# Input projections in another order, with the memory tokens loaded between them

## The chip, the cores and the metric

The kernel runs on the 8 cores of one Trainium2 chip. Every core runs the same program on its own tokens; they exchange nothing. Five engines of a core matter here: TensorE (PE in the profile, with PEld for its weight loads), VectorE (DVE), ScalarE (ACT), GpSimd (POOL) and SyncE (SP), which only issues loads. ScalarE issues the other DMAs. The metric is the device time in microseconds of the slowest of the eight cores.

## What is computed

One inference step of a decoder layer. All matrices are fp32, the model width is 2048, with 512 prompt tokens and 8 sample tokens.

```python
h = rmsnorm(x);  P = h @ w_in                  # 6400 columns: groups A, B, C, D
# A: short gated conv      y_A = B * conv3(C * H)
# B: retention, 4 heads    C: RWKV-7 recurrence, 8 heads of 64    D: conv31 module
x += concat[y_A, y_B, y_C, y_D] @ w_out
x += CrossAttn(rmsnorm(x), keys/values of rmsnorm(mem))      # 256 memory tokens
x += relu(rmsnorm(x) @ w_up)^2 @ w_down
```

For group C the reference makes the key vectors so (per head of 64):

```python
kk = hs(kc * p['k_k'])
kk = kk / jnp.maximum(jnp.sqrt(jnp.sum(kk * kk, axis=-1, keepdims=True)), 1e-12)
k4 = hs(kc.astype(f32) * (1.0 + (a - 1.0) * p['k_a'].astype(f32)))
```

The decay is `exp(-exp(w))`; the keys and values of the memory are `rmsnorm(mem) @ wk_x` and `@ wv_x`.

## The kernel before

A core holds 520 columns of tokens: 512 of the prompt that end with its own 64, and the 8 samples. The projections are 50 tiles of 128 output columns, in the order of the table `SLOTS`: 8 tiles of group D, 8 of C, 16 of B, and last a list `KA` of 18 tiles: six of group C, ("k", 0) to ("k", 5), and twelve of group A, three for each of four column groups, which I call convolution tiles. Each tile is two units of 512 KB of weights, 8 pieces of 128 rows each. Unit u is loaded by SyncE into one of four places of the ring `raw`.

There are two kinds of tile. A wide one computes all 520 columns: ScalarE makes `hi` from the unit (a rounded copy, `split`), VectorE the remainder `lo` (L371), and TensorE takes three products for each piece and half (L2130). A narrow one (`own_only`) computes the last 128 columns alone, straight from the fp32 unit (L2143), with a copy of x in fp32 that lies in `Y` (`x_own`). The convolution tiles, ("k", 1) and some others are narrow. Results stand in two banks of `gp` by turns and VectorE evicts them (`evict`, L984, L986), so the tile after next waits for the eviction of a tile.

The calls `pe_in(u)`, `act_in(u)` and `dve_in(u)` put the rest of the work behind unit u on each engine by tables of numbers: the token shift of group C (`c_shift`), four products for decay and gate (`c_lora`, L541, at `LORA_AT`), the norms of the keys (`c_square`, `c_norm` L570, `c_root`, `c_unit` L583 to L585, at `SQUARE_AT`, `KEY_UNITS`, `UNIT_AT`), the keys (`c_keys`, L599 to L601) and the scans of the decay (`c_decay`, L590, L592). `c_norm` multiplies the squares with a 128x128 block matrix, so that each of 128 partitions gets the sum of its head.

After the projections `c_pe`, `c_act` and `c_dve` start the recurrence over 8 chunks, with the key and value products of the memory woven in by ticks (`pe_mem`, `act_mem`, `dve_mem`). Ahead of it stands the preparation of the memory: SyncE loads the tokens in eight pieces into four places of 256 KB (`m_stage`, L2089), ScalarE and VectorE make `mh` and `ml` from them (L1135, L1173), TensorE their Gram matrix (L1105), whose diagonal gives the mean squares, and ones times these (L1110) gives them as a row. The state of the recurrence is turned by products with a unit matrix (L1288), after loads by ScalarE of the state (`cs_S`) and of r and v, which group C had stored in DRAM. The first key product (L1078) follows. The space of `m_stage` lies in part in the buffers of the key norms, and `mh` and `ml` lie over `Y`.

The order that SyncE follows at that place is written out:

```python
for n in range(RING):
    load(A["w_k"][n], U_K + n)
sp.wait_ge(S("c_vectors"), GT)
for i in range(PREP):
    if i == 2:
        sp.wait_ge(S("y_moved"), 2)
        ...
    sp.dma_start(m_stage[i % MS], A["mem_t"][:, 2 * i:2 * i + 2, :]).then_inc(S(f"staged{i % MS}"), 16)
for n in range(RING, K_UNITS):
    load(A["w_k"][n], U_K + n)
```

Of the kernel before, what the change touches and what calls it, by code (L numbers as in the profile page):

```python
# [42 lines left out]
KA = [("k", 0), ("k", 1), ("k", 2), ("a", 0), ("k", 3), ("a", 1), ("k", 4), ("k", 5), ("a", 2), ("a", 3)]  # L43
KA = [y for x in KA for y in ([x] if x[0] == "k" else [x + (part,) for part in range(3)])]
# [127 lines left out]
def program(nc, A, O):  # L172
    ctx = ExitStack()
    with ctx:
# [25 lines left out]
        c_rv = sb("c_rv", [P, 2, GT, NS])  # L200
        a_old, a_new = sb("a_old", [P, GT, 2, NS]), sb("a_new", [P, GT, 2 + 2 * NS])
# [79 lines left out]
        def x_own(k):  # L281

            return Y[:, k // 3, P * (k % 3):P * (k % 3) + P] if k < 12 else Y[:, k - 8, LATE0 - P:LATE0]
# [18 lines left out]
        a_up = wk(OFF_Y + 8 * T, GT, 2 + NP)  # L302
# [82 lines left out]
        def target(n):  # L385

            if n < R_S:
                return Y[:, 12 + n // 2, :] if n % 2 else d_sg[:, n // 2, :]
            if R_S <= n < B_S:
                return stg[:, n % 2, :]  # L390
            if B_S <= n < K_S:
                return (b_q, b_k, b_v, b_g)[(n - B_S) % 4]
            if not of_a(n):
                m = KA[n - K_S][1]
                return c_lo[:, m, :] if m < 2 else c_k[:, m - 2, :]
            j, part = a_part(n)
            return Y[:, j, :] if part == 2 else stg[:, part, :]
# [94 lines left out]
        def a_gated(dve, j):  # L492
# [3 lines left out]
            nc.vector.tensor_tensor(a_up[:, j, 2 + LATE0:], x[:, 0:P - NS], y[:, 0:P - NS], ALU.mult).then_inc(S("a_u"), 1)  # L496
            nc.vector.tensor_tensor(a_us[:, j, 2, :], x[:, P - NS:], y[:, P - NS:], ALU.mult).then_inc(S("a_u"), 1)

        def a_taps(dve, lane, j):

            dve.wait_ge(S("states_moved"), 2)
            dve.wait_ge(S("a_u"), 1 + 2 * (j + 1))
            taps = a_stage(j, 0)[:, P - OT:]
            for out, x in ((taps[:, 0:NOWN], lambda k: a_up[:, j, OWN0 + k:NP + k]), (taps[:, NOWN:], lambda k: a_us[:, j, k, :])):
# [5 lines left out]
            nc.vector.tensor_tensor(Y[:, j, own], Y[:, j, own], taps, ALU.mult).then_inc(S("a_done"), 1)  # L510
# [45 lines left out]
        def c_square(dve, lane, j):  # L556

            dve.wait_ge(S("c_shifted"), 8 + 2 + j + 1)
            lane.done(nc.vector.tensor_scalar(c_kk[:, j, :], c_k[:, j, :], pr("k_k", j), None, ALU.mult))
            lane.tell(nc.vector.tensor_tensor(c_norms(j), halves(c_kk[:, j, :]), halves(c_kk[:, j, :]), ALU.mult), S("c_kksq"), j + 1)  # L560

        def c_norm(pe, j):

            pe.wait_ge(S("c_kksq"), j + 1)
            if j < 2:
                pe.wait_ge(S("c_wa"), 2 * GT)
            else:
                pe.wait_ge(S("c_kkn"), j - 1)
            for h, (c0, c1) in enumerate(two_halves):
# [3 lines left out]
        def c_root(act, j):  # L573

            act.wait_ge(S("c_kk2"), j + 1)
            nc.scalar.activation(c_norms(j), mp[:, j % 2 * 2:j % 2 * 2 + 2, 0:H2], ACT.Sqrt).then_inc(S("c_kkn"), 1)

        def c_unit(dve, lane, j, half):

            cs = slice(*two_halves[half])  # L580
            d = c_norms(j)[:, half, :]
            dve.wait_ge(S("c_kkn"), j + 1)
            lane.done(nc.vector.tensor_scalar(d, d, 1e-12, None, ALU.max))  # L583
            lane.done(nc.vector.reciprocal(d, d))
            nc.vector.tensor_tensor(c_kk[:, j, cs], c_kk[:, j, cs], d, ALU.mult).then_inc(S("c_unit"), 1)  # L585

        def c_decay(dve, lane):

            dve.wait_ge(S("c_wa"), 2 * GT)
            lane.done(nc.vector.tensor_scalar(c_ld, c_ld, LD_SCALE, None, ALU.mult))  # L590
            for j in range(GT):
                lane.tell(nc.vector.tensor_tensor_scan(c_ld[:, j, 0:NP], notfirst[:, :], c_ld[:, j, 0:NP], 0.0, ALU.mult, ALU.add),  # L592
                          S("c_decay"), j + 1)

        def c_keys(dve, lane, j):

            d = c_d[:, j % 2, :]
            dve.wait_ge(S("c_unit"), 2 * (j + 1))
            lane.done(nc.vector.tensor_scalar(d, c_a[:, j, :], -1.0, pr("k_a", j), ALU.add, ALU.mult))  # L599
            lane.done(nc.vector.scalar_tensor_tensor(out=c_k[:, j, :], in0=d, scalar=1.0, in1=c_k[:, j, :], op0=ALU.add, op1=ALU.mult))  # L600
# [192 lines left out]
        LORA_AT, KEY_UNITS = (69, 70, 71, 72), (74, 80, 87, 90)  # L793
# [7 lines left out]
        SQUARE_AT, UNIT_AT, KEYS_AT = (70, 78, 86, 88), (76, 76, 84, 84, 89, 90, 92, 94), (86, 86, 91, 96)  # L801

        def pe_in(pe, u):
# [17 lines left out]
            if u in KEY_UNITS:  # L821
                c_norm(pe, KEY_UNITS.index(u))

        def act_in(act, u):
# [22 lines left out]
            if u == 12:  # L847
                act.dma_start(d_old, A["st_d"]).then_inc(S("d_old_loaded"), 16)
                act.dma_start(a_old[:, :, :, :], A["st_a"]).then_inc(S("a_old_loaded"), 16)
# [42 lines left out]
            if u in KEY_UNITS:  # L892
                c_root(act, KEY_UNITS.index(u))
            if u == 86:
                act.wait_ge(S("c_decay"), GT)
                nc.scalar.activation(c_ld[:, :, NP:], c_ld[:, :, NP:], ACT.Exp).then_inc(S("c_sw"), 1)
            if u == 95:
                act.wait_ge(S("c_shifted"), NC_T)
                act.dma_start(O["shift"], c_last[:, :, :]).then_inc(S("mix_stored"), 16)

        def dve_in(dve, lane, u):
# [41 lines left out]
            if u in SQUARE_AT:  # L943
                c_square(dve, lane, SQUARE_AT.index(u))
            if u == 84:
                c_decay(dve, lane)
            for n in range(2 * GT):
                if u == UNIT_AT[n]:
                    c_unit(dve, lane, n // 2, n % 2)
            for j in range(GT):  # L950
                if u == KEYS_AT[j]:
                    c_keys(dve, lane, j)

        def evict(dve, n):
# [27 lines left out]
            if own_only(n):  # L982
                to = a_stage(*a_part(n)) if of_a(n) and a_part(n)[1] < 2 else target(n)[:, late]
# [8 lines left out]
        m_stage = tuple(wk(off + 2 * NM * n, 2, NM) for off in (in0 + 18 * T, OFF_STG + 288) for n in range(2))  # L992
        MS = len(m_stage)
# [3 lines left out]
        W0 = 8 * T  # L997
# [46 lines left out]
        PREP = KT // 2  # L1044
# [12 lines left out]
        def k_bank(t):  # L1057

            return m_bank[(t + 1) % 2][:, 0:NM]
# [5 lines left out]
        def pe_keys(pe, n):  # L1065

            t, k0 = n // 2, n % 2 * UK
            if n == 0:
                pe.wait_ge(S("m_low"), KT)
            if n == 2:  # L1070
                pe.wait_ge(S("mem_root"), 2)
# [26 lines left out]
        def pe_mem(pe, tick):  # L1098

            for i in range(PREP if tick == F_FIRST - 1 else 0):  # L1100
                pe.wait_ge(S(f"staged{i % MS}"), 16 * (i // MS + 2))
                for j in range(2):
                    for b in range(2):
                        rows = m_stage[i % MS][:, j, b * P:(b + 1) * P]
                        last = nc.tensor.matmul(m_bank[b][:, 0:P], rows, rows, start=(i + j == 0), stop=(i == PREP - 1 and j == 1))  # L1105
                last.then_inc(S("gram"), 1)
            for n in units_at(tick):
                if n == 0:
# [1236 lines left out]
```

## Time and profile before

| | us |
|---|---|
| median of 3 runs (1345.91 to 1347.49) | 1346.36 |
| profiled execution | 1340.84 |
| its span, slowest core (core 4) | 1339.1 |
| spans of the eight cores | 1322.0 to 1339.1 |
| PE busy / DVE busy / ACT busy in the span | 1224.7 / 883.0 / 614.7 |

The rows further down are of core 4. A window gives the busy time of each engine in a stretch, the granted clock of TensorE as a share of its full speed, and the share of time in which the DMA engines were busy. In the timeline one row stands for several like instructions, with their count behind the x; a matmul of fp32 has two records. The chain of waits is followed back from the last instruction.

### The profile page before, as it was taken

The numbers are of one execution on the slowest core, as the hardware profiler recorded it, in microseconds if no ns is written. First come the engines' busy times: TensorE is split into PE (matmuls) and PEld (weight loads), VectorE is DVE, ScalarE is ACT, GpSimd is POOL, SyncE is SP. The second block draws the span as 40 slices with busy tenths as digits, with TensorE's granted clock in tenths as the row PEclk, the third lists the DMA queues.
The fourth block names the chain that finished last, engine by engine and source line by source line (L and its number), as shares of the span: only waits on it lengthen the run. The fifth ranks groups of instructions, "written<-read, shape, count | busy, mean of one in ns | idle before, by whom it ended". The sixth has DMA issues, their size and how long they took to land.

```text
span 1339.1 us, 23089 instructions; the slowest of 8 cores (1322.0 to 1339.1 us)
## 1 busy us (share of the span) xinstructions
PE 1224.7 (91%) x9380; PEld 927.2 (69%) x9380; DVE 883.0 (66%) x1446; ACT 614.7 (46%) x771; POOL 3.1 (0%) x10
## 2 busy tenths in 40 slices
PE   6998999899995999999999858889999999999997
PEld 6998999898994999987876434435555555445544
DVE  4794334343595666655666755549899888877876
ACT  4502112223103333333334645447788677666765
POOL 0000000000000000000000000000000000000000
PEclk9998999899997999999999989999999999999999
DMA  9838344524637553434458899759999999999996
GB/s 274 261 112 246 119 142 132 156 92 148 200 108 191 178 159 119 148 122 139 139 146 294 224 335 330 251 170 299 335 335 331 328 334 335 331 331 338 332 331 230
DMA packets 102522, 305.57 MB, mean 228 GB/s; under 512 B 13192, under 2 KB 30088, under 8 KB 101772
## 3 DMA queue, kind: packets, MB, share of 16 engines
q1 hardware_dynamic: 80656, 277.61, 64.1%
q10 hardware_dynamic: 21760, 26.48, 6.6%
q8 instruction: 74, 1.21, 0.4%
q14 instruction: 32, 0.26, 0.1%
HBM read 294.72 MB, written 9.33 MB: 227 GB/s over the span
## 4 chain that ended last, share of the span: by engine, by line
PE 53%; DMA 29%; DVE 9%; ACT 4%; issue 2%; SPq 1%; ACTq 0%; DVEq 0%
DMA work<-in_w_down 12%; PE gp L1832 11%; PE gp L2130 11%; DMA raw<-in_w_in 6%; DVE lo L371 5%; PE gp L2143 5%; PE mp L1095 4%; DMA work<-in_w_up 4%; PE mp L1078 4%; PE gp L1078 4%; PE gp L1095 3%; ACT hi L2036 3%; DMA raw<-in_w_up 3%; DMA raw<-in_w_q 2%; PE mp L1311 2%
## 5 line engine op out<-in xcount | busy, mean ns | idle before, releaser
L2036 ACT ACTIVATE hi<-raw 128x1024 fp32r<-128x1024 f32 x214 | 225.7, 1057 | 389.4 <-DMA raw<-in_w_in 117.5
L371 DVE TENSOR_TENSOR lo<-work,hi 128x1024 fp32r<-128x1024 f32 x236 | 285.9, 1223 | 88.1 <-ACT hi L2036 83.8
L371 DVE TENSOR_TENSOR lo<-raw,hi 128x1024 fp32r<-128x1024 f32 x214 | 259.6, 1220 | 74.0 <-ACT hi L2036 72.6
L2036 ACT ACTIVATE hi<-work 128x1024 fp32r<-128x1024 f32 x236 | 249.0, 1061 | 103.2 <-DMA work<-in_w_down 37.7
L1832 PE MATMUL gp<-hi,own_parts 128*65 128x512 f32 x832 | 266.7, 402 | 15.5 <-DVE lo L371 11.1
L2130 PE MATMUL gp<-x_parts,hi 128*128 128x260 f32 x1088 | 203.6, 289 | 6.4 <-DVE lo L371 6.4
L2130 PEld LDWEIGHTS gp<-x_parts,hi 128*128 128x128 f32 x1088 | 172.2, 193 | 7.7 <-issue 5.6
L1832 PEld LDWEIGHTS gp<-hi,own_parts 128*65 128x65 f32 x832 | 109.2, 138 | 98.5 <-issue 19.5
L1832 PE MATMUL gp<-hi,hidden_parts 128*65 128x512 f32 x512 | 163.1, 400 | 13.0 <-DVE lo L371 12.5
L1832 PE MATMUL gp<-lo,own_parts 128*65 128x512 f32 x416 | 165.6, 398 | 0.0
L2130 PE MATMUL gp<-x_parts,lo 128*128 128x260 f32 x544 | 156.1, 287 | 0.0
L1832 PEld LDWEIGHTS gp<-hi,hidden_parts 128*65 128x65 f32 x512 | 66.0, 136 | 73.6 <-DVE lo L371 32.1
L2143 PE MATMUL gp<-work,raw 128*128 128x128 f32 x864 | 107.5, 284 | 4.2 <-DMA raw<-in_w_in 4.2
L2143 PEld LDWEIGHTS gp<-work,raw 128*128 128x128 f32 x864 | 103.1, 198 | 6.5 <-DMA raw<-in_w_in 3.7
L2130 PEld LDWEIGHTS gp<-x_parts,lo 128*128 128x128 f32 x544 | 104.9, 193 | 0.0
L1832 PE MATMUL gp<-lo,hidden_parts 128*65 128x512 f32 x256 | 101.4, 396 | 0.0
L1832 PEld LDWEIGHTS gp<-lo,own_parts 128*65 128x65 f32 x416 | 57.3, 138 | 41.0 <-issue 2.0
L1832 PEld LDWEIGHTS gp<-lo,hidden_parts 128*65 128x65 f32 x256 | 34.9, 136 | 24.8 <-issue 0.4
L986 DVE TENSOR_TENSOR work<-gp,work 128x520 f32<-128x520 f32 x17 | 11.9, 698 | 50.5 <-PE gp L2130 50.4
L2143 PE MATMUL gp<-work,raw_first 128*128 128x128 f32 x192 | 28.7, 299 | 12.1 <-DMA raw_first<-in_w_in 12.1
L1078 PE MATMUL gp<-mh,hi 128*128 128x256 f32 x128 | 37.4, 292 | 0.0
L1078 PE MATMUL mp<-mh,hi 128*128 128x256 f32 x128 | 37.4, 292 | 0.0
(360 smaller groups left out, 1555.7 us busy)
## 6 DMA issues: line engine op xcount, KB each, us to landing
raw<-in_w_in SPq DMA_DIRECT2D x88, 512.0 KB, 5.3
work<-in_w_up SPq DMA_DIRECT2D x86, 512.0 KB, 13.0
work<-in_w_down SPq DMA_DIRECT2D x86, 512.0 KB, 16.4
raw<-in_w_up SPq DMA_DIRECT2D x42, 512.0 KB, 14.2
raw<-in_w_down SPq DMA_DIRECT2D x42, 512.0 KB, 16.5
raw<-in_w_k SPq DMA_DIRECT2D x32, 512.0 KB, 4.3
raw<-in_w_v SPq DMA_DIRECT2D x32, 512.0 KB, 3.7
work<-in_w_out SPq DMA_DIRECT2D x22, 512.0 KB, 7.3
```

The costliest lines, as they stand in the source:

```text
L371: nc.vector.tensor_tensor(lo[:, u % RING, :], raw_slot(u), hi[:, u % RING, :].bitcast(F32), ALU.subtract).then_inc(lo_made, 1)
L986: nc.vector.tensor_tensor(halves(target(n)), gphalf(n % 2), halves(rstdx[:, :]), ALU.mult).then_inc(evac, 1)
L1078: last = nc.tensor.matmul(k_bank(t), x[:, s, w], y[:, k, :], start=a, stop=b)
L1095: last = nc.tensor.matmul(m_bank[m], x[:, k, rows], y[:, s, w], start=a, stop=b)
L1311: last = nc.tensor.matmul(w_banks[z][r, bk, c:c + CH], a[r, p, :], b[r, p, :], start=start, stop=stop)
L1832: last = nc.tensor.matmul(bank, x[:, k, :], y[:, s, w], start=a, stop=b)
L2036: nc.scalar.activation(hi[:, u % RING, :], raw_slot(u), ACT.Copy).then_inc(hi_ready, 1)
L2130: last = nc.tensor.matmul(gp[:, par, h, 0:c1 - c0], w, m[:, c0:c1], start=a, stop=b)
L2143: last = nc.tensor.matmul(gp[:, par, 1, 0:P], raw_slot(u + q)[:, kt * P:(kt + 1) * P], x_own(k), start=(k == 0), stop=(k == KT - 1))
```

## The change

The tiles of the list `KA` come in another order: the six of group C first, then the twelve convolution tiles. When the wide tiles are done, the first half of x's space is free. The memory tokens go there whole (`m_raw`, four loads of 512 KB that SyncE issues between the units 81 to 88), and so do the reloads of r and v, the fp32 copy of x that the narrow tiles read (`x_own_two`, from tile 41 on) and the results of the convolution. Splitting the tokens, their Gram matrix and mean squares move from the stretch after the projections to places between the convolution tiles (`m_high`, `m_low`, `m_gram`, `m_total`). The parts of y go to `ym` by ScalarE, earlier.

The norms of the keys become rows: the product of the squares with 32 columns of the block matrix leaves the sums of tile j in partitions 32j to 32j+31, ScalarE takes one root and VectorE one reciprocal for all four tiles, and a product with 32 rows of `pick` spreads them back (`c_back`). ScalarE takes the squares and the factor 1 + (a-1) k_a (`c_less`). The scale of the decay moves into the exponentials.

On SyncE, from the end of the projection weights on; `raw` is the ring of weight units, `work<-in_mem_t` a load of memory tokens. Before:

```order
L2058 DMA raw<-in_w_in 128x1024 x79
L2058 DMA raw<-in_w_k 128x1024 x4
L2089 DMA work<-in_mem_t 128x512 x8
L2058 DMA raw<-in_w_k 128x1024 x28
L2058 DMA raw<-in_w_v 128x1024 x32
```

After (three more token loads, with two units behind each, stand ahead of these rows):

```order
L2104 DMA raw<-in_w_in 128x1024 x2
L2123 DMA work<-in_mem_t 128x1024
L2104 DMA raw<-in_w_in 128x1024 x12
L2104 DMA raw<-in_w_k 128x1024 x32
L2104 DMA raw<-in_w_v 128x1024 x32
```

The token loads stand between the last twenty units of the projections, and the key weights follow without a break.

On TensorE, at the end of the projections; L570 is the last norm product, L2143 a piece of a narrow tile, L1279 the spread of the decay, L1288 the turn of the state, L1105 the Gram matrix. Before (30 more rows of L1105 follow, then L1110 and the first key product):

```order
L570 MATMUL mp<-work,blk 128x260 x2
L2143 MATMUL gp<-work,raw 128x128 x72
L1279 MATMUL mp<-eye,work 64x64 x8
L1288 MATMUL gp<-eye,work 64x64 x8
L1105 MATMUL mp<-work 128x128
L1105 MATMUL gp<-work 128x128
```

After; L2183 is now a piece of a narrow tile, L824 the Gram matrix, L830 the sum over partitions, L1333 the spread, L1178 the first key product. Ahead of these rows seven more groups of L824 stand behind a unit each, and before them the four `c_back`:

```order
L824 MATMUL mp<-work 128x128 x4
L2183 MATMUL gp<-work,raw 128x128 x16
L830 MATMUL mp<-own_sum,ones 128x256
L2183 MATMUL gp<-work,raw 128x128 x32
L1333 MATMUL mp<-eye,work 64x64 x8
L1178 MATMUL mp<-mh,hi 128x256
```

The Gram matrix stands between the convolution tiles, and the first key product comes right after the spread; the turn of the state comes two key units later.

The diff, cut:

```diff
-KA = [("k", 0), ("k", 1), ("k", 2), ("a", 0), ("k", 3), ("a", 1), ("k", 4), ("k", 5), ("a", 2), ("a", 3)]
-KA = [y for x in KA for y in ([x] if x[0] == "k" else [x + (part,) for part in range(3)])]
+KA = [("k", m) for m in range(6)] + [("a", j, part) for j in range(4) for part in range(3)]
...
+        FULL_END, MOVED_AT = 2 * (K_S + 6), K_S + 6 + 3
+        W0 = 8 * T
+        m_raw = wk(W0, KT, NM)
+        x_own_two = (wk(W0 + 5376, 4, 3 * P), wk(W0 + 7424, 4, P))
...
+        def c_square(act, j):
+            act.wait_ge(S("c_shifted"), 8 + 2 + j + 1)
+            nc.scalar.activation(c_kk[:, j, :], c_k[:, j, :], ACT.Copy, scale=pr("k_k", j)).then_inc(S("c_kksq"), 1)
+            nc.scalar.activation(c_norms(j), halves(c_k[:, j, :]), ACT.Square, scale=pr("k_k", j)).then_inc(S("c_kksq"), 1)
         def c_norm(pe, j):
...
-                last = nc.tensor.matmul(mp[:, j % 2 * 2 + h, 0:H2], blk[:, :], c_norms(j)[:, h, :], start=True, stop=True)
+                last = nc.tensor.matmul(mp[rows, h, 0:H2], blk[:, 48:80], c_norms(j)[:, h, :], start=True, stop=True)
+        def c_invert(dve, lane):
+            dve.wait_ge(S("c_kkn"), 1)
+            lane.done(nc.vector.tensor_scalar(c_inv, c_inv, 1e-12, None, ALU.max))
+            nc.vector.reciprocal(c_inv, c_inv).then_inc(S("c_unit"), 1)
+        def c_back(pe, j):
+            pe.wait_ge(S("c_unit"), 1 if j < 2 else j)
+            rows = slice(32 * j, 32 * j + 32)
+            for h in range(2):
+                last = nc.tensor.matmul(mp[:, j % 2 * 2 + h, 0:H2], pick[rows, :], c_inv[rows, h, :], start=True, stop=True)
+            last.then_inc(S("c_kk2"), 1)
...
         def c_keys(dve, lane, j):
+            dve.wait_ge(S("c_kk2"), GT + j + 1)
+            nc.vector.tensor_tensor(halves(c_kk[:, j, :]), halves(c_kk[:, j, :]), mp[:, j % 2 * 2:j % 2 * 2 + 2, 0:H2], ALU.mult).then_inc(S("c_unit"), 1)
+            dve.wait_ge(S("c_less"), 1 + j + 1)
+            lane.done(nc.vector.tensor_tensor(c_k[:, j, :], c_k[:, j, :], c_d[:, j % 2, :], ALU.mult))
...
+        def m_gram(pe, k0):
+            if k0 == 0:
+                pe.wait_ge(S("c_unit"), 1 + GT)
+            for k in range(k0, k0 + 2):
+                if k % 4 == 0:
+                    pe.wait_ge(S(f"staged{k // 4}"), 32)
+                for b in range(2):
+                    rows = m_raw[:, k, b * P:(b + 1) * P]
+                    last = nc.tensor.matmul(mp[:, 2 + b, 0:P], rows, rows, start=(k == 0), stop=(k == KT - 1))
...
-        LORA_AT, KEY_UNITS = (69, 70, 71, 72), (74, 80, 87, 90)
+        LORA_AT, NORM_AT, BACK_AT = (69, 70, 71, 72), (74, 75, 77, 79), (82, 83, 84, 85)
+        GRAM_AT, MOVE_AT, HIGH_AT, LOW_AT = 86, 77, 84, 86
...
+            if u == MOVE_AT:
+                act.wait_ge(unit_done, FULL_END)
+                for one, two in zip(x_own_at, x_own_two):
+                    nc.scalar.activation(two, one, ACT.Copy).then_inc(S("x_own"), 1)
...
+                act.dma_start(cs_S, A["st_wkv"]).then_inc(S("c_st_loaded"), 16)
...
+                act.dma_start(c_r, pt[:, 0:GT, mine1]).then_inc(S("c_again"), 16)
+                act.dma_start(c_v, pt[:, 8:8 + GT, :]).then_inc(S("c_again"), 16)
...
             spread(0, c_ld)
+            pe_mem(pe, F_FIRST)
             pe.wait_ge(S("c_st_loaded"), 16)
...
-            pe_mem(pe, F_FIRST - 1)
-            pe_mem(pe, F_FIRST)
...
+                if n in M_AT:
+                    if n == M_AT[0]:
+                        sp.wait_ge(unit_done, FULL_END)
+                    c = M_AT.index(n)
+                    sp.dma_start(m_raw[:, 4 * c:4 * c + 4, :], A["mem_t"][:, 4 * c:4 * c + 4, :]).then_inc(S(f"staged{c}"), 16)
```

## Rows read from the trace of the kernel before

**Rows 1.** windows; us, PE, PEld, DVE, ACT, POOL busy (instructions), PEclk, DMA share, GB/s.

```profile
20.00:40.00 20.00, 16.45 (x127) 15.86 (x126) 12.51 (x29) 12.79 (x27) 0.00 (x0) 0.91 1.00 321
384.40:407.90 23.50, 22.90 (x197) 22.32 (x195) 20.09 (x40) 1.95 (x3) 0.00 (x0) 1.00 0.73 223
407.90:438.85 30.95, 13.83 (x99) 12.98 (x99) 16.11 (x40) 10.57 (x21) 0.37 (x2) 0.72 0.80 190
438.85:712.00 273.15, 273.15 (x3621) 240.01 (x3620) 170.23 (x319) 98.37 (x148) 0.00 (x0) 1.00 0.46 146
1029.00:1314.00 285.00, 266.89 (x1130) 146.91 (x1128) 230.55 (x206) 199.42 (x206) 0.00 (x0) 0.99 1.00 333
```

**Rows 2.** chain of waits; start us, us, what.

```profile
333.65 11.47 PE gp L2130 x96
...
408.02 9.32 DMA raw<-in_w_k
420.25 8.88 DMA work<-in_mem_t
```

**Rows 3.** timeline of PE; start us, us, engine, line, operation, tiles, count, idle before.

```profile
314.94 1.15 PE L541 MATMUL mp<-work 64*128 64x260 f32 x8
...
319.08 2.05 PE L2143 MATMUL gp<-work,raw 128*128 128x128 f32 x16
321.07 1.15 PE L541 MATMUL mp<-work 64*128 64x260 f32 x8
...
358.93 0.77 PE L2130 MATMUL gp<-x_parts,hi 128*128 128x260 f32 x2 [2.21 <-DVE lo L371]
...
359.71 0.64 PE L2130 MATMUL gp<-x_parts,hi 128*128 128x260 f32 x2
...
360.36 0.64 PE L2130 MATMUL gp<-x_parts,hi 128*128 128x260 f32 x2
...
384.41 5.52 PE L2143 MATMUL gp<-work,raw 128*128 128x128 f32 x48
389.76 1.04 PE L570 MATMUL mp<-work,blk 128*128 128x260 f32 x4
390.64 9.09 PE L2143 MATMUL gp<-work,raw 128*128 128x128 f32 x80
...
419.54 1.12 PE L1288 MATMUL gp<-eye,work 64*64 64x64 f32 x16 [10.94 <-DMA work<-in_st_wkv]
...
436.51 0.39 PE L1105 MATMUL gp<-work 128*128 128x128 f32 x2
436.74 0.39 PE L1105 MATMUL mp<-work 128*128 128x128 f32 x2
...
438.85 0.47 PE L1078 MATMUL gp<-mh,hi 128*128 128x256 f32 x1
```

**Rows 4.** timeline of SP, the stretch of the token loads.

```profile
408.39 24.97 SPq L2089 DMA_DIRECT2D work<-in_mem_t  x8
```

**Rows 5.** timeline of DVE, one half of a key norm.

```profile
372.03 1.78 DVE L584 RECIPROCAL work<-work 128x260 f32<-128x260 f32 x1
```

**Rows 6.** DMA at 20 to 45 us; issues at 330 to 440 us.

```profile
DMA packets 2849, 8.05 MB, mean 322 GB/s; under 512 B 226, under 2 KB 1303, under 8 KB 2845
...
raw<-in_w_in SPq DMA_DIRECT2D x21, 512.0 KB, 5.0
raw<-in_w_k SPq DMA_DIRECT2D x8, 512.0 KB, 6.7
work<-in_mem_t SPq DMA_DIRECT2D x8, 256.0 KB, 8.1
```

**Rows 7.** the page's groups of instructions: busy us, mean ns, idle before.

```profile
L2036 ACT ACTIVATE hi<-raw 128x1024 fp32r<-128x1024 f32 x214 | 225.7, 1057 | 389.4 <-DMA raw<-in_w_in 117.5
...
L371 DVE TENSOR_TENSOR lo<-raw,hi 128x1024 fp32r<-128x1024 f32 x214 | 259.6, 1220 | 74.0 <-ACT hi L2036 72.6
...
L986 DVE TENSOR_TENSOR work<-gp,work 128x520 f32<-128x520 f32 x17 | 11.9, 698 | 50.5 <-PE gp L2130 50.4
```

More of the change, by code:

```diff
@@ L587, in c_decay, with c_root @@
[L587 to L593, printed above, removed]
-        def c_keys(dve, lane, j):
[L597 to L600, printed above, removed]
+        def c_root(act):
+            act.wait_ge(S("c_kk2"), GT)
+            nc.scalar.activation(c_inv, mp[:, 0:2, 0:H2], ACT.Sqrt).then_inc(S("c_kkn"), 1)
@@ new lines, in c_invert @@
+        def c_invert(dve, lane):
[4 more added lines that the diff above has]
+            pe.wait_ge(S("c_unit"), 1 if j < 2 else j)
+            rows = slice(32 * j, 32 * j + 32)
+            for h in range(2):
+                last = nc.tensor.matmul(mp[:, j % 2 * 2 + h, 0:H2], pick[rows, :], c_inv[rows, h, :], start=True, stop=True)
+            last.then_inc(S("c_kk2"), 1)
@@ new lines, in c_less, with c_decay @@
+        def c_less(act, j):
+            if j == 0:
+                act.wait_ge(S("c_shifted"), NC_T)
+                act.wait_ge(S("c_less"), 1)
+            if j >= 2:
+                act.wait_ge(S("c_vectors"), j - 1)
+            nc.scalar.activation(c_d[:, j % 2, :], c_a[:, j, :], ACT.Identity, scale=pr("k_a", j), bias=less[:, j:j + 1]).then_inc(S("c_less"), 1)
+        def c_decay(dve, lane, j):
+            if j == 0:
+                dve.wait_ge(S("c_wa"), 2 * GT)
+            lane.tell(nc.vector.tensor_tensor_scan(c_ld[:, j, 0:NP], notfirst[:, :], c_ld[:, j, 0:NP], 0.0, ALU.mult, ALU.add),
+                      S("c_decay"), j + 1)
@@ L942, in dve_in @@
                 b_dve(dve, lane, h, step)
[L943 to L952, printed above, removed]
+            if u in DECAY_AT:
+                c_decay(dve, lane, DECAY_AT.index(u))
+            if u == 68:
+                a0, _ = PRM["k_a"]
+                for n in range(2):
+                    lane.done(nc.vector.tensor_reduce(pick[:, 64 * n:64 * n + 1], ident[:, 16 * n:P:32], AX, ALU.add))
+                    lane.done(nc.vector.tensor_copy(pick[:, 64 * n + 1:64 * n + 64], pick[:, 64 * n:64 * n + 1].broadcast_to([P, 63])))
+                nc.vector.tensor_scalar(less[:, :], prm[:, a0:a0 + GT], -1.0, 1.0, ALU.mult, ALU.add).then_inc(S("c_less"), 1)
+            if u == 80:
+                c_invert(dve, lane)
+            if u in KEYS_AT:
+                c_keys(dve, lane, KEYS_AT.index(u))
+            if LOW_AT <= u < LOW_AT + KT // 2:
+                m_low(dve, 2 * (u - LOW_AT))
+            if u == 94:
+                dve.wait_ge(S("gram"), KT // 2)
+                for b in range(2):
+                    lane.done(nc.vector.tensor_tensor(own_sum[:, b, :], mp[:, 2 + b, 0:P], ident[:, :], ALU.mult))
+                nc.vector.tensor_reduce(mem_rs[:, :], own_sum[:, :, :], AX, ALU.add).then_inc(S("mem_ms"), 1)
+            if u == 96:
+                dve.wait_ge(S("mem_root"), 2)
+                nc.vector.reciprocal(m_row, m_row).then_inc(S("mem_scales"), 1)
+                nc.vector.reciprocal(mem_rs[:, :], mem_rs[:, :]).then_inc(S("mem_scales"), 1)
         def evict(dve, n):
@@ L982, in evict @@
             if own_only(n):
-                to = a_stage(*a_part(n)) if of_a(n) and a_part(n)[1] < 2 else target(n)[:, late]
+                to = target(n)[:, late] if not of_a(n) else a_out[:, a_part(n)[0], :] if a_part(n)[1] == 2 else a_stage(*a_part(n))
                 nc.vector.tensor_tensor(to, gp[:, n % 2, 1, 0:P], rstdx[:, late], ALU.mult).then_inc(evac, 1)
@@ L1098, in pe_mem @@
         def pe_mem(pe, tick):
[L1100 to L1106, printed above, removed]
             for n in units_at(tick):
-                if n == 0:
-                    pe.wait_ge(S("mem_ms"), 1)
-                    nc.tensor.matmul(m_bank[0][:, 0:NM], ones[:, :], m_row, start=True, stop=True).then_inc(S("mem_sums"), 1)
                 if n >= F_UNITS:
```

189 lines of the change are left out of this document (81 added, 108 removed).

## The prediction

> **What bounds the kernel now.** Read the windows first: from 438.85 to 712.00 us TensorE is busy 273.15 of 273.15 us, and from 1029 to 1314 us the DMA share is 1.00 at 333 GB/s [rows 1]. Between them, and for most of the time before, one of these two is the limit. The exception is 407.90 to 438.85: 30.95 us with 13.83 us of TensorE at a granted clock of 0.72 [rows 1]. The chain of waits says what happens there: 9.32 us for the first key weights and 8.88 us, the longest of several, for memory tokens [rows 2]; the first key product starts at 438.85 [rows 3]. SyncE says why: its eight token loads take from 408.39 to 433.36, since each waits for a place in `m_stage` [rows 4]. The weights for the keys had been asked for already; what is late is the tokens, which had no space while the projections ran.
>
> Just ahead, from 384.40 to 407.90, TensorE is busy 22.90 of 23.50 us at clock 1.00 while DMA is at 0.73 [rows 1]. So the convolution tiles as they stand are nearly hidden under DMA prefetch, and the recurrence tiles, whose 11.47 us each is TensorE's alone [rows 2], give DMA slack. The change takes these apart: wide tiles first, where DMA idles, and the twelve narrow ones in a row, with the token loads between them.
>
> **The change part by part.** Both programs are the same on TensorE up to the end of the third recurrence tile (the second wide one). The first of the four decay products follows; it starts at 314.94 and takes 1.15 us [rows 3], so I count from its end, about 316.0. I sum TensorE's work from there to the first key product, which now is at 438.85 [rows 3].
>
> *Moved wide tiles.* Three remain, 11.5 us each [rows 2]: 34.5. Three decay products of 1.15 us stand between their halves; the narrow unit after one takes 1.99 us from start to start (319.08 to 321.07) instead of 1.78 (a third of 384.41 to 389.76) [rows 3], so I add 0.2 to each: 4.0. Their weights are prefetched: ring slots are freed while the preceding wide product runs.
>
> *Moved convolution tiles.* 24 units of 16 records at 1.79 us (five took 9.09 with their tail, three took 5.35) [rows 3]: 42.9.
>
> *Key norms as rows.* Per tile there were one product (389.76 to 390.64, 0.88 us [rows 3]) and two reciprocals of 1.78 us on VectorE [rows 5]. Now there are two small products per tile, eight in all, of two matmuls each over 260 columns. The trace has none with 32 rows or columns; I take 0.88 plus the 0.2 of a switch, about 1.0 each, so 8.0 (bounds 0.5 and 1.3: 4 and 10.4). VectorE does the reciprocal once, on 520 columns, 3.5 us by twice the row, instead of eight halves, 14.2. ScalarE takes the squares and the factors; it is idle most of this stretch (1.95 us busy of 23.50 [rows 1]), which hides them and the new copies of x and y. The folded decay scale saves VectorE one step and costs nothing.
>
> *Memory tokens.* The Gram matrix is 64 records at 0.225 us per pair when warm (436.51 to 436.74) [rows 3]: 7.2 us, now between the units, and 0.4 for the sum over partitions. Then 0.7 for the first spread. The four loads wait for nothing that SyncE isn't already past: the unit ahead of them waits for a later product.
>
> Sum: 34.5 + 4.0 + 42.9 + 8.0 + 7.2 + 0.4 + 0.7 = 97.7, so 413.7 with no wait.
>
> *Waits that the change adds.* (a) DMA. The first four narrow units are in the ring by the time the wide tiles end (near 355). From about 358 the queue owes, up to the unit that TensorE wants near 375 (the ninth): five units, two token loads of 0.52 MB and the reloads of r and v with their states, 1.3 MB, which have moved here too: 5.0 MB, at 322 GB/s (the opening stretch with a full queue [rows 6]) 15.5 us, and some 2 us to land (5.0 us for a weight unit now [rows 6], less two units of 1.6 us ahead of it): about 375.7, so a stall near 1 us; the following ones come in time. (b) VectorE. The Gram product needs the banks of the last key tile, and VectorE comes to that only after one reciprocal, three key steps (three operations of 0.70 us each [rows 7]) and the first part of the fourth, evictions and taps; queued behind these on VectorE are evictions, on which TensorE's tile after next waits. By adding these up I get 383.8 against 382.8 on TensorE: 1 us. (c) The sum over partitions waits about 0.4 us for VectorE's diagonal. (d) One fall of the clock: after an idle of 2.21 us the wide product at 358.93 ran five triples of records at 0.65 us (360.36 less 359.71) instead of 0.36 (11.47/32), 1.4 us lost [rows 2, 3]. I count one. Together 3.8: first key product at 417.5.
>
> (e) The first key weights. Their load can now be issued only when a late narrow unit is done, near 409.5; landing about 3.3 us later, as the queue is no longer full (an estimate between the 2 us above and the 5.0 of a weight unit; bounds 2 and the 6.7 of the key weights now [rows 6]), and 1.06 and 1.22 us for the split [rows 7]: 415.1, under the end of the projections; at the upper bound it adds about 3 us. Now these splits lie in the wait for tokens.
>
> *After the first key.* The turn of the state, 1.12 us at 419.54 [rows 3], lay in the wait; it now stands behind two key units, and VectorE reaches its first step about 1 us late, having the last taps and splits in front. That gives back 2 us.
>
> Net: 438.85 - 417.5 - 2 = 19.4 us. From there on every load waits for splits or products in the program, none for a clock on the wall, so the rest shifts as a block; the recurrence's own work is unchanged. The profiled execution took 1340.84 us for a span of 1339.1 (the table of times), 0.4% under the median of 1346.36; 19.4 us off the median gives **1327**.
>
> **The rivals.**
> *A: the narrow stretch becomes a wait for DMA.* If landings are those of the busy queue now, 6.7 and 8.1 us [rows 6], a ring of four gives a unit every (7.4 + 1.8 + 0.2)/4 = 2.35 us instead of 1.79; 12 units are not covered by prefetch or by Gram products, so 6.7 us, and (e) at its upper bound 3.4: 10 us, **1337**. For it: tokens and reloads fall into the same 20 us. Against it: the whole stretch owes some 14.4 MB in 55 us, 262 GB/s, below 322. The Trainium skill, "DMA: Bandwidth & Descriptors", section Issuing engines are not separate DMA queues, says that transfers started on different engines run on the same DMA engines and interleave; by that ScalarE's reloads delay the weights, as this rival has it.
>
> *B: slower, TensorE runs the stretch at the lower clock.* If the short stalls between narrow units keep the clock at 1.2 GHz, work of 58 us (from the norms on) takes 1.8 times as long (triples of 0.65 against 0.36 [rows 3]): 46 us more, **1373**. It decides from the point where 19.4/46, 42% of the stretch, is at the lower clock. Against it: in the opening 20 to 40 us, narrow units at DMA share 1.00, the clock was 0.91, and 1.00 at 384 to 408 [rows 1]. [...]
>
> *C: the shift is absorbed* because the recurrence waits for something other than its start: **1346**. Against it: TensorE has no idle time from 438.85 to 712 [rows 1], and nothing there was waiting for an earlier event.
>
> *D: everything hides.* No stall, no clock fall, row products at 0.5 us, no late VectorE: 413.7 less 4, 29 us gained: **1317**.
>
> **How the numbers follow.** Forecast 0.63 (14 to 25 us gained), A 0.20, D 0.07, C 0.05, B 0.05. Two programs of this kernel can be told apart from about 0.2%, 2.7 us. Faster: forecast, A and D, 0.90; within 0.2%: 0.05; slower: 0.05. The range takes the forecast, A and D, 1317 to 1338, and leaves B and C out.
>
> **What would show it.** In the changed profile: no wait on memory tokens over 2 us in the chain; three wide tiles in a row with no idle; the convolution units at 1.8 to 2.8 us each with the Gram products between them; granted clock near 1.00 there; first key product near 417.5, 21 us earlier; and the steps behind it in the same distances as now, about 2 us longer once. Wrong would be narrow units 2.4 us apart (A), a clock under 0.8 in the stretch (B), or a first key early with the first w_out unit not earlier (C).

## The result, and the profile of the changed kernel

| | before | changed |
|---|---|---|
| median, us (20 runs each, side by side) | 1347.06 | 1336.87 |
| ratio, 95% interval | | 0.993 [0.9906, 0.9954] |
| profiled execution, us | 1340.84 | 1338.71 |
| its span, slowest core | 1339.1 (core 4) | 1336.9 (core 2) |

The changed kernel is faster by 0.7%, some 9.4 us. The forecast was 19.4: right in sign, twice too large in size, and the time lies in the range because rival A was in it. One thing is needed to read single times: in either kernel the two cores of a pair (0-1, 2-3, 4-5, 6-7) sometimes run a whole execution at a mean clock of 0.96 instead of 0.98 and end 11 to 15 us later (16 of 76 pairs here; cores 2 and 3 in the changed kernel's profile). That blurs every median, so I compare below the stretch that the change touches, on all eight cores: from the start of the first decay product to the start of the second spread (that of the keys, behind two or three key units).

First the chain of waits of the changed kernel's slowest core, core 2 (start us, us, what):

```profile
342.41 11.70 PE gp L2168 x96
365.85 11.07 DMA raw<-in_w_in
424.64 9.27 DMA raw<-in_w_k
```

The memory tokens, 8.88 us in [rows 2], are gone from it. In their place stands a wait for projection weights inside the narrow stretch, which the forecast priced at 1 us. TensorE's timeline shows it at over 3 us on one core of each pair and at 1.4 us or less on the other. Core 1 (start us, us, engine line operation tiles xcount [idle before <-releaser]):

```profile
304.70 1.15 PE L547 MATMUL mp<-work 64*128 64x260 f32 x8
...
350.31 1.06 PE L578 MATMUL mp<-work,blk 128*32 128x260 f32 x4
351.31 3.84 PE L2183 MATMUL gp<-work,raw 128*128 128x128 f32 x32
356.07 3.84 PE L2183 MATMUL gp<-work,raw 128*128 128x128 f32 x32
360.89 2.02 PE L2183 MATMUL gp<-work,raw 128*128 128x128 f32 x16 [0.98 <-DVE work L1087]
362.84 1.14 PE L597 MATMUL mp<-work 32*128 32x260 f32 x4
363.91 2.05 PE L2183 MATMUL gp<-work,raw 128*128 128x128 f32 x16
365.89 1.14 PE L597 MATMUL mp<-work 32*128 32x260 f32 x4
...
375.59 1.16 PE L824 MATMUL mp<-work 128*128 128x128 f32 x8 [0.48 <-DVE work L619]
376.59 1.95 PE L2183 MATMUL gp<-work,raw 128*128 128x128 f32 x16
378.37 1.06 PE L824 MATMUL mp<-work 128*128 128x128 f32 x8
...
399.36 7.33 PE L2183 MATMUL gp<-work,raw 128*128 128x128 f32 x64
406.61 0.68 PE L1333 MATMUL mp<-eye,work 64*64 64x64 f32 x16
408.26 0.39 PE L1178 MATMUL mp<-mh,hi 128*128 128x256 f32 x1 [0.97 <-DVE lo L378]
...
416.24 0.68 PE L1333 MATMUL mp<-eye,work 64*64 64x64 f32 x16 [1.35 <-DVE work L1481]
```

This core came to its first spread when the forecast said: 101.9 us after the first decay product (forecast 416.8 less 314.94, 101.9), and the cores 1, 3, 5 and 7 after 101.6 to 102.3. Its partner, core 0:

```profile
311.72 1.15 PE L547 MATMUL mp<-work 64*128 64x260 f32 x8
...
363.09 2.05 PE L2183 MATMUL gp<-work,raw 128*128 128x128 f32 x16
368.10 2.48 PE L2183 MATMUL gp<-work,raw 128*128 128x128 f32 x16 [2.95 <-DMA raw<-in_w_in]
370.88 3.02 PE L2183 MATMUL gp<-work,raw 128*128 128x128 f32 x16 [0.30 <-DMA raw<-in_w_in]
373.83 1.14 PE L597 MATMUL mp<-work 32*128 32x260 f32 x4
...
417.58 0.68 PE L1333 MATMUL mp<-eye,work 64*64 64x64 f32 x16
420.94 0.58 PE L1178 MATMUL mp<-mh,hi 128*128 128x256 f32 x1 [2.68 <-DVE lo L378]
...
430.46 0.68 PE L1333 MATMUL mp<-eye,work 64*64 64x64 f32 x16 [1.50 <-DVE work L1481]
```

The sixth and seventh narrow units wait 3.25 us for their weights and then run in 2.48 and 3.02 us instead of 2.05, since the clock fell after the idle time: 4.6 us. The first key then comes 3.36 us behind the spread instead of 1.65, and behind that longer wait the clock falls again. Core 0 in the first key products:

```profile
421.00:424.00 3.00, 3.00 (x14) 3.00 (x15) 1.16 (x3) 1.19 (x2) 0.37 (x2) 0.50 1.04 337
```

The granted clock is 0.50, and the first two key units, up to the turn, take 7.3 us where core 1 needs 5.95 at clock 1.00. Core 1 needs 111.5 us for the whole stretch, core 0 118.7; before, 129.5 on the mean of the eight. Of the 7.2 us between the two, 4.0 arise ahead of the first spread and 3.2 behind it. Who held the weights up is told by the issues of core 0 (SyncE's queue, then ScalarE's):

```profile
355.65 2.11 SPq L2104 DMA_DIRECT2D raw<-in_w_in  x2
357.81 0.63 SPq L2123 DMA_DIRECT2D work<-in_mem_t  x1
360.41 2.12 SPq L2104 DMA_DIRECT2D raw<-in_w_in  x2
...
355.34 0.34 ACTq L968 DMA_DIRECT2D work<-in_st_wkv  x1
355.77 0.39 ACTq L971 DMA_DIRECT2D work<-proj_scratch  x1
356.19 0.53 ACTq L972 DMA_DIRECT2D work<-proj_scratch  x1
```

and by the windows of cores 1 and 0 (stretch, its length, busy time of PE, PEld, DVE, ACT, POOL with counts, granted clock, DMA share, GB/s); the first of each core is the stretch from 46 to 54 us behind its first decay product:

```profile
core 1: us, PE busy (x) PEld busy (x) DVE busy (x) ACT busy (x) POOL busy (x), PEclk, DMA share, GB/s
350.70:358.70 8.00, 8.00 (x63) 6.75 (x61) 3.81 (x7) 5.14 (x9) 0.00 (x0) 1.00 1.01 378
...
core 0: us, PE busy (x) PEld busy (x) DVE busy (x) ACT busy (x) POOL busy (x), PEclk, DMA share, GB/s
357.72:365.72 8.00, 7.43 (x56) 5.98 (x53) 3.81 (x7) 5.13 (x9) 0.00 (x0) 1.00 1.00 300
...
365.00:370.00 5.00, 2.05 (x17) 1.90 (x16) 2.71 (x1) 1.76 (x4) 0.00 (x0) 0.96 1.01 343
370.00:375.00 5.00, 4.70 (x24) 3.91 (x23) 1.94 (x8) 0.00 (x0) 0.00 (x0) 0.70 1.00 311
```

Within 3 us the stretch asks for two weight units (the second is the sixth narrow one), one token load and 1.3 MB of reloads, 2.9 MB together, and the sixth unit is wanted 9.5 us after SyncE's first issue. Core 1 moved 378 GB/s and got it in time. Core 0 moved 300 with its DMA engines as fully busy and did not.

### The profile page after: what moved, and what is told of

Same layout as the page of the kernel before. It is cut to its first block, busy times and chain, and to the rows that moved or that the text cites. A ratio compares the mean times of both kernels' runs of the same rounds, so it can differ in the third digit from the quotient of the medians.

```text
span 1336.9 us, 23096 instructions; the slowest of 8 cores (1305.5 to 1336.9 us)
## 1 busy us (share of the span) xinstructions
PE 1240.9 (93%) x9396; PEld 938.3 (70%) x9396; DVE 862.6 (65%) x1417; ACT 624.0 (47%) x784; POOL 3.1 (0%) x10
## 4 chain that ended last, share of the span: by engine, by line
PE 61%; DMA 26%; DVE 6%; ACT 4%; issue 2%; SPq 1%; ACTq 0%; DVEq 0%
PE gp L2168 15%; PE gp L1878 13%; DMA raw<-in_w_down 10%; PE gp L2183 7%; DMA work<-in_w_up 6%; DMA raw<-in_w_in 4%; DVE lo L378 4%; PE mp L1195 4%; PE gp L1178 4%; PE gp L1195 3%; PE mp L1178 3%; ACT hi L2082 3%; DMA work<-in_w_q 3%; DMA work<-in_w_down 2%; PE mp L1364 2%
## 5 line engine op out<-in xcount | busy, mean ns | idle before, releaser
L2168 PE MATMUL gp<-x_parts,hi 128*128 128x260 f32 x1088 | 209.2, 294 | 0.0
L2168 PEld LDWEIGHTS gp<-x_parts,hi 128*128 128x128 f32 x1088 | 178.7, 202 | 2.2 <-issue 1.3
L1878 PE MATMUL gp<-hi,hidden_parts 128*65 128x512 f32 x512 | 163.6, 401 | 11.9 <-DVE lo L378 10.8
L2168 PE MATMUL gp<-x_parts,lo 128*128 128x260 f32 x544 | 158.9, 292 | 0.0
L2183 PE MATMUL gp<-work,raw 128*128 128x128 f32 x864 | 113.7, 293 | 6.6 <-DMA raw<-in_w_in 6.5
L2183 PEld LDWEIGHTS gp<-work,raw 128*128 128x128 f32 x864 | 108.3, 206 | 10.0 <-DMA raw<-in_w_in 6.7
L2168 PEld LDWEIGHTS gp<-x_parts,lo 128*128 128x128 f32 x544 | 109.9, 202 | 0.0
L1087 DVE TENSOR_TENSOR work<-gp,work 128x128 f32<-128x128 f32 x33 | 9.6, 291 | 51.8 <-PE gp L2183 48.5
L2183 PE MATMUL gp<-work,raw_first 128*128 128x128 f32 x192 | 29.8, 309 | 12.5 <-DVE work L2254 9.5
L1178 PE MATMUL mp<-mh,hi 128*128 128x256 f32 x128 | 37.6, 293 | 1.3 <-DVE lo L378 1.3
## 6 DMA issues: line engine op xcount, KB each, us to landing
work<-in_w_down SPq DMA_DIRECT2D x86, 512.0 KB, 16.3
```

The costliest lines, as they stand in the source:

```text
L1087: nc.vector.tensor_tensor(to, gp[:, n % 2, 1, 0:P], rstdx[:, late], ALU.mult).then_inc(evac, 1)
L1178: last = nc.tensor.matmul(k_bank(t), x[:, s, w], y[:, k, :], start=a, stop=b)
L1878: last = nc.tensor.matmul(bank, x[:, k, :], y[:, s, w], start=a, stop=b)
L2168: last = nc.tensor.matmul(gp[:, par, h, 0:c1 - c0], w, m[:, c0:c1], start=a, stop=b)
L2183: last = nc.tensor.matmul(gp[:, par, 1, 0:P], raw_slot(u + q)[:, kt * P:(kt + 1) * P], x_own(k, t), start=(k == 0), stop=(k == KT - 1))
```

## The experiments

The stretch is read from each core's timeline; "first" is the mean of the four cores with the shorter span of their pair, "second" that of the other four. Wait: TensorE's idle time for weights from the first decay product to the first spread.

| kernel | wait, second cores, us | stretch, first / second, us | ratio to before |
|---|---|---|---|
| before, two profiles | 0 to 1.4 | 129.5 / 129.4, 131.2 / 130.9 | 1 |
| changed, first profile | 3.3 to 3.7 | 112.7 / 119.1 | 0.993 |
| changed, two more | 2.9 to 8.1 | 113.8 / 119.2, 113.6 / 120.9 | 0.9885, 0.9935 |
| reloads late | 0 to 1.3 | 112.5 / 113.6 | 0.9856 |
| tokens late | 1.7 to 3.1 | 111.8 / 118.1 | 0.9883 |
| tokens and reloads later | 0.2 to 2.4 | 110.7 / 116.2 | 0.9876 |
| reloads and stores late | 0 to 1.4 | 112.9 / 112.0, 112.2 / 112.5 | 0.9866, 0.9872 |
| reloads late, turn first | 0.4 to 1.4 | 114.7 / 116.4 | 0.9906 |
| reloads, stores late, turn first | 0.5 to 1.4 | 114.7 / 115.3 | 0.9886 |
| reloads late, norms undone | 0 to 2.5 | 112.0 / 114.0 | 0.9926 |
| reloads late, tokens after | 10.6 to 12.2 (of it 7.9 to 9.0 tokens) | 120.8 / 123.6 | 0.9944 |

The intervals of the ratios are 0.002 to 0.007 to either side, so the stretch decides between neighbours, not the ratio.

**The changed kernel again.** No edit, two profiles on other chips.

> The changed kernel as it is, for a second profile. Theory 1 (the gain was halved by a wait for weights in the narrow stretch, on the later core of each pair 0-1, 2-3, 4-5, 6-7): again four cores pass the seventh narrow unit with at most 1.5 us of wait and four stall 3 to 6 us there, the slow ones being the later of each pair, 10 to 20 us longer in span; time 0.993 of before. Theory 2 (a lower clock on cores 2 and 3 long before the stretch set the end): the time follows their granted clock, near 0.96, and the stall in the stretch is not on the slowest core.

> The changed kernel again, on the chip of the next run, so that both can be told apart there. From the first decay product to the second spread: 111 to 113 us on cores without the stall, 116 to 120 on the others; time 0.988 to 0.993 of before.

The pattern came back, 0.9885 [0.984, 0.9929] and 0.9935 [0.9915, 0.9956]. The stretch differs between the cores of a pair by 5.4 and 7.3 us; two second cores needed 123.3 and 126.0 us, more than the 116 to 120 expected. The rate of the burst parts the 24 cores of the three profiles without exception: from 44 to 54 us behind the first decay product nine cores moved 303 to 338 GB/s and waited at most 1.8 us, fifteen moved 202 to 298 and waited 2.7 us or more. Not every first core is free: on three pairs, whose first decay products start within 2.5 us of each other (310.7 and 309.2 us on cores 0 and 1), both wait 2.7 us or more; on the other nine they start 4.6 to 7.0 us apart, and only the later core does. Theory 2 holds for single executions, not for the change: pairs at clock 0.96 are there in the runs of before as well, and the stall stands on cores at 0.98 too.

**Reloads late.** The three lines go from behind unit 77 to behind unit 88.

```diff
             if u == MOVE_AT:
...
+            if u == 88:
                 act.dma_start(cs_S, A["st_wkv"]).then_inc(S("c_st_loaded"), 16)
...
                 act.dma_start(c_r, pt[:, 0:GT, mine1]).then_inc(S("c_again"), 16)
                 act.dma_start(c_v, pt[:, 8:8 + GT, :]).then_inc(S("c_again"), 16)
```

> Only the three reloads by ScalarE (state, r, v; 1.3 MB) move, from behind unit 77 to behind unit 88, where DMA was busy for 0.5 to 0.7 of the time. Theory 1 with the reloads as cause: 1.3 MB at some 320 GB/s is 4 us less ahead of the units 81 and 82, so the stall of the later cores falls from 3 to 6 us to under 1.5 and the cold units behind it (2.5 and 3.0 us) run at 1.8 to 2.0; the slowest core gains 5 to 6 us, ratio to before 0.989. Rival (the later core of a pair is held up by its partner, whatever is asked): stall still about 3 us, within 2 us of the changed kernel, 0.992. Theory 2 (low clock before the stretch): stall gone, but the slowest core within 2 us.

The second cores gain nearly what the first have: 113.6 us, 5.5 less than in the changed kernel, while the first stay where they were (112.5 for 112.7). The slowest of them, core 1 (L2184 is a narrow unit now):

```profile
362.53 3.84 PE L2184 MATMUL gp<-work,raw 128*128 128x128 f32 x32
367.70 2.02 PE L2184 MATMUL gp<-work,raw 128*128 128x128 f32 x16 [1.34 <-DMA raw<-in_w_in]
369.66 1.14 PE L597 MATMUL mp<-work 32*128 32x260 f32 x4
...
413.41 0.68 PE L1334 MATMUL mp<-eye,work 64*64 64x64 f32 x16
416.47 0.58 PE L1179 MATMUL mp<-mh,hi 128*128 128x256 f32 x1 [2.38 <-DVE lo L378]
```

The sixth unit has no wait, the seventh 1.34 us, and no unit runs cold. In the runs beside it, over pairs at the higher clock alone, the second core of a pair ended 10.8 us earlier than before with the changed kernel and 16.1 with this one, the first core 16.3 and 15.1. The ratio, 0.9856 [0.9784, 0.9928] beside 0.9885 [0.984, 0.9929], does not part the two here.

**Tokens late**, alone and with the reloads.

```diff
-            half, X_AT, M_AT = KT // 2, (2, 3, 5, 7), (81, 83, 85, 87)
+            half, X_AT, M_AT = KT // 2, (2, 3, 5, 7), (83, 86, 88, 90)
```

> Only the token loads move: behind the units 83, 86, 88 and 90 instead of 81, 83, 85 and 87. Theory 1 with the tokens as cause: one token load (0.52 MB) less ahead of unit 81, two less ahead of 82 to 84, 1.6 to 3.2 us less stall; some of it comes back where the Gram product then waits for the last tokens (under 1 us). Slowest core gains 2 to 4 us, ratio 0.991. Rival (partner): within 2 us of the changed kernel.

> Both moves at once, the reloads now behind unit 91. Theory 1: no wait for weights in the narrow stretch on any core beyond 1 us; all cores gain what the earlier core of a pair gains now, 18 to 22 us from the first decay product to the second spread; ratio 0.986 to 0.988. The reloads might now arrive late for the recurrence (wait for c_again) and take back 1 to 3 us, or crowd the first key weights. Rival (partner): ratio 0.992.

Alone it gains 1 us on the second cores, less than the 2 to 4 expected: the tokens are the smaller part of what holds the weights up. With the reloads behind unit 91 two second cores waited 2.2 and 2.4 us again, now for late projection units, and the first key came 4.4 us behind the spread on second cores instead of 3.2: so late the loads crowd the first key weights, as feared. On the second cores both together are worse than the reloads alone (116.2 for 113.6 us), on the first better (110.7 for 112.5).

**Stores late.** The two stores of the convolution's state, whose rows are a few bytes long, go from the end of the projections to step 3 of the second chunk; VectorE waits for the copies alone.

```diff
-            act.wait_ge(S("states_moved"), 6)
-            act.dma_start(O["conv_a_p"], a_new[:, :, 0:2]).then_inc(S("conv_a_stored"), 16)
...
+                if step == 3 and i == 1:
+                    act.wait_ge(S("states_moved"), 6)
+                    act.dma_start(O["conv_a_p"], a_new[:, :, 0:2]).then_inc(S("conv_a_stored"), 16)
...
-                    dve.wait_ge(S("conv_a_stored"), 32)
+                    dve.wait_ge(S("states_moved"), 6)
```

> Reloads behind unit 88 as before, and the two stores of the convolution's state (rows of a few bytes each) move from the start of the recurrence's stretch into its second chunk. Theory 3 (the first key weights land late because these small stores, of the core or of its partner, make every weight packet take 0.4 to 1.6 us instead of 0.16 to 0.2): the way from the first spread to the second falls from 9.6 to 14.6 us to 9 to 10 on every core, VectorE's waits for it gone; 2 to 4 us on the later cores. Rival 3 (the key weights are late because their load is issued late, when the last convolution units are done): the first key comes as late as in the run with the reloads moved, 1.0 to 4.2 us behind the spread, and nothing is gained.

> Reloads behind unit 88 and the small stores in the second chunk: the best of the versions so far by the later core of a pair. Theory (the narrow stretch lost its gain to the reloads): 110 to 113 us on nearly all cores, the later core of a pair 4 to 5 us faster than in the changed kernel beside it, the earlier one the same; ratio to before 0.985 to 0.987. Rival (chance of the runs before): within 1.5 us of the changed kernel on both cores of a pair.

Both are the same kernel, on two chips. Theory 3 fell in the main: the first key still comes 2.3 to 3.0 us behind the spread, as rival 3 has it, that it is late because it is asked for late. Some 1 to 1.5 us go on second cores, instead of 2 to 4. As a whole it is the best version: beside the changed kernel on one chip 0.9872 [0.9844, 0.99] against 0.9935 [0.9915, 0.9956].

**Turn first.** The turn of the state goes back ahead of the first key units.

```diff
             spread(0, c_ld)
-            pe_mem(pe, F_FIRST)
             pe.wait_ge(S("c_st_loaded"), 16)
             pe.wait_ge(evac, evicted(IN_T - 1))
...
             last.then_inc(S("c_turned"), 1)
+            pe_mem(pe, F_FIRST)
```

> Reloads behind unit 88, and the turn of the state again ahead of the first two key units, as it stood before the change. The prediction gave 2 us for its move. If so, the turn (0.7 us) hides in the wait for the first key weights and VectorE starts earlier, so the wait at the second spread (1.4 us) goes: 1.5 to 2 us less from the first spread to the second. Rival: the second spread waits for VectorE's taps and splits anyway, and under 0.7 us is gained.

> All three: reloads late, stores late, turn first. Theory: from the first decay product to the second spread 108 to 111 us on all eight cores (112 to 120 in the changed kernel); the two cores of a pair within some 8 us of each other, as in the kernel before; ratio to before 0.983 to 0.986. If only the reloads matter: 0.9856 as with these alone.

Slower by 2 to 3 us in the stretch, in both, where 1.5 to 2 us less were expected. Core 5 of the first:

```profile
421.74 0.68 PE L1334 MATMUL mp<-eye,work 64*64 64x64 f32 x16
426.61 1.12 PE L1343 MATMUL gp<-eye,work 64*64 64x64 f32 x16 [4.19 <-DVE work L1088]
427.66 0.58 PE L1179 MATMUL mp<-mh,hi 128*128 128x256 f32 x1
```

The turn needs the last tile's bank, whose eviction (L1088) stands on VectorE behind the remainders of the first two key units, and these wait for late weights. So the change's order was worth 2 to 3 us here, which I had not seen.

**Norms undone.** Four products with the whole block matrix, a root each and eight reciprocals, in the order of the change.

```diff
-                last = nc.tensor.matmul(mp[rows, h, 0:H2], blk[:, 48:80], c_norms(j)[:, h, :], start=True, stop=True)
+                last = nc.tensor.matmul(mp[:, j % 2 * 2 + h, 0:H2], blk[:, :], c_norms(j)[:, h, :], start=True, stop=True)
...
-            if u in BACK_AT:
-                c_back(pe, BACK_AT.index(u))
...
-            if u == 80:
-                c_invert(dve, lane)
+            for n in range(2 * GT):
+                if u == 76 + n:
+                    c_unit(dve, lane, n // 2, n % 2)
```

> Reloads behind unit 88, and the key norms undone: four products with the whole block matrix, a root for each, eight reciprocals of 1.78 us on VectorE, no products that spread back. By the terms of the prediction TensorE saves 8.0 less four times 0.9, 4.4 us, and VectorE has 10.7 us more ahead of the keys and of the Gram product. Theory of the prediction (the rows pay because VectorE is the limit there): the first Gram product waits 5 to 9 us for VectorE instead of 0.5, the way to the first spread gets 1 to 5 us longer. Rival (VectorE has room): the wait stays under 3 us and the way gets 2 to 4 us shorter.

Between both theories: the first spread comes after 101.9 and 102.0 us, with rows after 101.7 and 101.5. Core 1:

```profile
355.56 1.04 PE L579 MATMUL mp<-work,blk 128*128 128x260 f32 x4
...
361.04 3.84 PE L2177 MATMUL gp<-work,raw 128*128 128x128 f32 x32 [0.87 <-DVE work L1081]
366.61 3.84 PE L2177 MATMUL gp<-work,raw 128*128 128x128 f32 x32 [1.73 <-DVE work L1081]
373.63 3.61 PE L2177 MATMUL gp<-work,raw 128*128 128x128 f32 x16 [3.18 <-DVE work L1081]
```

TensorE has 4.4 us less to do and waits 5.8 us for evictions behind the reciprocals. In this stretch the rows only pay for themselves.

**Tokens after.** The new space and four loads at once, but loaded behind the first four key units, with split and Gram product after the projections.

```diff
-                if n in M_AT:
...
             for n in range(K_UNITS):
                 load(A["w_k"][n], U_K + n)
+                if n == RING - 1:
+                    for c in range(4):
+                        sp.dma_start(m_raw[:, 4 * c:4 * c + 4, :], A["mem_t"][:, 4 * c:4 * c + 4, :]).then_inc(S(f"staged{c}"), 16)
```

> Reloads behind unit 88, but the memory tokens are loaded behind the first four key units and split and multiplied after the projections, in the new space and in four loads at once. It parts the gain: what the order and the space give, and what the place between the convolution tiles gives. Estimate: projections end 8 us earlier (no Gram product between the units), the last token lands 12 to 13 us after that, then 4 to 5 us of split, diagonal and root: second spread 122 to 125 us after the first decay product, half of the gain gone. If the early place is all of it: 128 to 130, as in the kernel before. If it is nothing (the four loads at once do it): 113 to 116.

The total came as estimated, 120.8 and 123.6 us; its parts did not: TensorE waited 7.3 to 9.0 us for the first tokens, and the Gram product behind them took 8.7. Core 1 (L824 is the Gram product):

```profile
393.72 5.62 PE L2161 MATMUL gp<-work,raw 128*128 128x128 f32 x48 [0.51 <-DMA raw<-in_w_in]
406.90 8.72 PE L824 MATMUL mp<-work 128*128 128x128 f32 x64 [7.55 <-DMA work<-in_mem_t]
416.78 0.70 PE L830 MATMUL mp<-own_sum,ones 128*128 128x256 f32 x2 [1.16 <-DVE mem_rs L2265]
```

Of some 17 to 18 us between the kernel before and the version with late reloads, the place between the convolution tiles gives 9, and the new order and space, with all the rest of the change, the other 8.

**The kernel before again.**

> The kernel before, for a second profile on this chip: is its first decay product at 307 us on the mean of the eight cores (305 to 308: the same as the 308 to 310 of the changed kernel's profiles, or 2 us earlier), and are its cores alike within 3 us from there to the second spread (125.9 to 135.1 in the first profile)?

Its first decay product starts at 312.7 us on the mean, later than expected (306.7 in its first profile, 308.7 to 314.3 in the three of the changed kernel), and its eight cores need 129.9 to 132.8 us for the stretch. So the program ahead of the stretch takes the same time within its spread, and the difference between the cores of a pair in this stretch came with the change.

## Why the prediction was right or wrong

- **What bounds the kernel: right.** The wait for tokens and the state, 14 to 20 us per core before, is zero in the changed profile, and the stretch behind it shifts with its start: the second core of a pair gained 10.3 us in the stretch in the first profile, and 10.8 at the end over the runs beside the second.
- **The sum of TensorE's work: right in its terms, and its total in part by luck.** Norms (1.00 from start to start, 1.07 for those that spread back) and Gram products (0.90 per group, 7.3 in all) came as priced. The narrow units did so only behind one another (1.79); the eleven among the norm products took 1.88 to 2.05, 1.6 us more together. Core 1 had 100.4 us of work up to the first spread where 98.1 were priced, and 1.5 us of waits where 3.8 were: the forecast's 101.9 came out because two errors cancelled. What the norms' rows bring was not tested by the sum: with them undone the first spread came within 0.5 us of the same time.
- **Wait (a), DMA, was the step that failed.** It was mis-sized: 1 us was forecast, on second cores 3.3 to 3.7 were measured (up to 8.1 in another profile). I summed what the queue owed up to the ninth narrow unit. The debt comes due earlier: 2.9 MB stand ahead of or beside the sixth unit, because the reloads are issued within the same 2 us as its load. And I took one rate, 322 GB/s, where the cores showed 300 and 378. An estimate from these rows: 2.9 MB and the forecast's 2 us to land end 9.7 us behind the first issue at 378 GB/s, 11.0 at 322 and 11.7 at 300, and the unit is due after 9.5. So the early due time alone makes 1.5 us of core 0's 2.95, and the slower burst most of the rest. Moving the reloads by eleven units brought the wait to 0 to 1.3 us, so that the stall needs them where they stood is shown. Tokens moved alone gained 1 us.
- **How much of the miss that is.** The second cores took 119.1 us for the 110.5 forecast. Of these 8.6 us, 4.3 lie ahead of the first spread, where (a) is, and 4.3 behind it (12.9 for 8.6); the first cores miss 2.2, all behind it. Those belong to (e) and to what follows the first key.
- **Waits (b) to (d).** VectorE ahead of the Gram product: 0.48 for 1 us. The total: no wait for 0.4. The clock fall: 1.4 us on core 0 (2.48 and 3.02 against 2.05), as priced, but only where weights were late; none on core 1. A second fall was not counted: on the cores 0, 3 and 5 the first two key units ran in part at clock 0.50, behind the wait for their weights, and took 7.3 to 8.6 us instead of 5.95. VectorE also held up one narrow tile of core 1, by 0.98 us.
- **(e), the first key weights: missed, inside its bound.** Forecast as hidden; the first key came 2.3 us behind the spread on the mean instead of 0.7, since the load is issued when unit 96 frees its place (401.33 on core 1) and landing and splits take longer than the last units.
- **After the first key: 2 us given back, 3.2 measured** (first key to second spread 6.3 before, 9.5 after), part of it that fall of the clock; it would have been more in the old order.
- **Rival A's cause was there, on the second cores only.** That its price, 10 us, fits (1337 against 1336.87) is luck, as its form doesn't: there was no pitch of 2.35 us, but one stall at the sixth and seventh unit, and 1.79 us a unit behind it. The rule cited there (the Trainium skill, "DMA: Bandwidth & Descriptors", section Issuing engines are not separate DMA queues) was what counted: ScalarE's reloads took DMA time from SyncE's weights, and the run with late reloads shows it.
- **Rivals B, C, D: no.** In the narrow stretch the granted clock fell to 0.70 in one window of 5 us on core 0, behind its stall, and stayed at 1.00 on core 1; the shift was not absorbed.
- **The slowest core sets the time,** and I worked with one core's sum. The first cores of the pairs came within 1 to 4 us of the forecast (111.5 to 114.8 us for 110.5) and the other four decided: a step of the prediction should have asked what differs between cores.

## What to carry over

Add up a burst of loads at every consumer inside it, not at the end: here the debt was furthest behind its due time at the sixth unit, just after the issue, not at the ninth. Loads that are wanted late belong behind those that are wanted soon, also when another engine issues them; a delay of eleven units for 1.3 MB was worth 5.5 us on the cores that decide. Where eight cores run one program, read the stretch on all of them before and after, since the slowest one is the result.

## What was not expected

With DMA engines at a share of 1.00, one core of a pair moved 378 GB/s in the burst and its partner 300, in the same stretch of the same program, which it reached 7 us later in its own time. The Trainium skill, "HBM Reference", section Specifications (TRN2), says that the two cores of a domain share its bandwidth and that a core alone measures above its share; these rows do not contradict it, and the three pairs on which both cores reach the burst within 2.5 us, and both are slow, fit it. The records of the cores have no common clock, so that the bursts overlapped is inferred from the spans, and no run here took the partner's load away: this part stays open. Shown is that over the 24 cores the stall goes with the slower burst, and that it ends on either core when the reloads come later; what makes the burst slow is not.
